# The first row fetches of a PEER layer at down tile 14 instead of 17, in a hybrid decoder trunk

### What does this kernel compute?

```python
def peer_layer(x, norm_g, w_query, sub_keys, expert_down, expert_up):
    ...
    def block(xb):
        q = (xb @ w_query).reshape(-1, PEER_HEADS, 2, PEER_DKEY // 2)
        sc = jnp.einsum('thpc,hpkc->thpk', q, sub_keys).astype(jnp.float32)
        s1, i1 = lax.top_k(sc[:, :, 0], PEER_TOPK)
        s2, i2 = lax.top_k(sc[:, :, 1], PEER_TOPK)
        cand = (s1[..., :, None] + s2[..., None, :]).reshape(-1, PEER_HEADS, PEER_TOPK * PEER_TOPK)
        top, ci = lax.top_k(cand, PEER_TOPK)
        e1 = jnp.take_along_axis(i1, ci // PEER_TOPK, axis=-1)
        e2 = jnp.take_along_axis(i2, ci % PEER_TOPK, axis=-1)
        idx = e1 * PEER_NKEYS + e2
        g = jax.nn.softmax(top, axis=-1)
        hid = jax.nn.gelu(jnp.einsum('td,thkd->thk', xb, expert_down[idx]).astype(jnp.float32))
        return jnp.einsum('thk,thkd->td', (g * hid).astype(xb.dtype), expert_up[idx])
```

### What does the change do?

Three numbers of the schedule become smaller by three: the tile of the first fetch, and with it that of the first six; the tile by which the k-th of the 60 dots in the ranking part is reckoned, and with it the tile of the fetch that refills its buffer. VectorE's own order of steps and dots, and everything from tile 73 on, stays as it is.

```diff
         def dot_tile(k):
 
             if k < ROUTE_DOTS:
-                return 19 + k * 51 // ROUTE_DOTS
+                return 16 + k * 51 // ROUTE_DOTS
             k -= ROUTE_DOTS
...
-        GATHER_DOWN_AT = [17 + k // 2 if k < DOWN_RING else after_dot(k - DOWN_RING) for k in range(P)]
+        GATHER_DOWN_AT = [14 + k // 2 if k < DOWN_RING else after_dot(k - DOWN_RING) for k in range(P)]
```

### Where does the old version spend its time?

One profiled execution on the slowest core, in us unless ns is written; L12 is line 12 of the kernel. 1 busy time (PEld: TensorE's weight loads), 2 busy tenths in 40 slices (PEclk: granted clock), 3 DMA queues, 4 the chain that ended last, 5 costly groups with the idle time before them and its releaser, 6 DMA issues.

```text
span 3197.1 us, 46510 instructions
## 1 busy us (share of the span) xinstructions
PE 3114.7 (97%) x17852; PEld 2956.4 (92%) x17852; DVE 2168.1 (68%) x3972; ACT 1366.5 (43%) x2503; POOL 1896.7 (59%) x1079
## 2 busy tenths in 40 slices
PE   7998999999999999999999999999999999999999
PEld 6766799999999999999988878999899999999999
DVE  5255247997775699999822311779967647999996
ACT  4354223336886333333333332333378853333332
POOL 4322447997656666666454653589855666666663
PEclk9998999999999999999999999999999999999999
DMA  3211237997999899999632222489879998999994
GB/s 122 79 35 39 85 103 243 322 326 276 341 335 349 325 358 355 342 360 348 229 107 93 79 93 85 142 286 323 299 275 330 343 362 319 346 354 356 345 350 171
DMA packets 260221, 801.86 MB, mean 251 GB/s; under 512 B 23968, under 2 KB 73120, under 8 KB 259488
## 3 DMA queue, kind: packets, MB, share of 16 engines
q1 hardware_dynamic: 186272, 530.41, 47.0%
q0 software_dynamic: 73728, 268.47, 22.2%
HBM read 699.17 MB, written 99.61 MB: 250 GB/s over the span
## 4 chain that ended last, share of the span: by engine, by line
PE 59%; DVE 29%; issue 5%; ACT 4%; POOL 2%; DMA 1%; DVEq 0%; ACTq 0%; POOLq 0%
PE banks L271 14%; PE banks L272 14%; PE banks L273 14%; DVE banks L1404 7%; DVE arena L1411 6%; PE banks L1213 5%; DVE weights_lo L238 3%; ACT operand_hi L1074 3%; DVE arena L1271 2%; PE banks L286 1%; PE banks L287 1%; PE banks L288 1%; DVE gathered_rows L1271 1%; POOL weights_lo L238 1%; PE banks L1181 1%
## 5 line engine op out<-in xcount | busy, mean ns | idle before, releaser
L238 POOL TENSOR_TENSOR weights_lo<-raw_ring,weights_hi 128x1024 fp32r<-128x1024 f32 x498 | 1210.5, 2431 | 879.2 <-ACT weights_hi L232 877.1
L271 PE MATMUL banks<-operand_hi,weights_hi 128*128 128x384 f32 (+1 forms) x4648 | 1600.0, 344 | 14.4 <-DVE operand_lo L1417 10.1
L272 PE MATMUL banks<-operand_lo,weights_hi 128*128 128x384 f32 (+1 forms) x4648 | 1584.9, 341 | 0.0
L273 PE MATMUL banks<-operand_hi,weights_lo 128*128 128x384 f32 (+1 forms) x4648 | 1584.8, 341 | 0.0
L271 PEld LDWEIGHTS banks<-operand_hi,weights_hi 128*128 128x128 f32 x4648 | 873.9, 188 | 42.2 <-DVE operand_lo L1417 13.3
L272 PEld LDWEIGHTS banks<-operand_lo,weights_hi 128*128 128x128 f32 x4648 | 873.9, 188 | 21.5 <-issue 1.4
L273 PEld LDWEIGHTS banks<-operand_hi,weights_lo 128*128 128x128 f32 x4648 | 873.2, 188 | 21.6
L232 ACT CAST weights_hi<-raw_ring 128x1024 fp32r<-128x1024 f32 x624 | 652.4, 1046 | 149.1 <-PE banks L273 75.1
L1074 ACT CAST operand_hi<-arena 128x384 fp32r<-128x384 f32 x256 | 130.6, 513 | 655.3 <-DVE arena L1411 649.3
L1112 ACT ACTIVATE arena<-banks 128x384 f32<-128x384 f32 x256 | 126.0, 492 | 546.4 <-PE banks L273 531.4
L1411 DVE TENSOR_TENSOR arena<-arena 128x384 f32<-128x384 f32 x256 | 319.2, 1251 | 2.5 <-DMA arena<-gate_scratch 2.5
(11 more groups left out here) (198 smaller groups left out, 2900.3 us busy)
## 6 DMA issues: line engine op xcount, KB each, us to landing
raw_ring<-weight_tiles SPq DMA_DIRECT2D x624, 512.0 KB, 5.1
gate_scratch<-arena SPq DMA_DIRECT2D x24, 2048.0 KB, 14.3
arena<-gate_scratch SPq DMA_DIRECT2D x128, 384.0 KB, 8.6
hid_scratch<-arena SPq DMA_DIRECT2D x60, 768.0 KB, 7.3
arena<-hid_scratch SPq DMA_DIRECT2D x120, 384.0 KB, 7.0
arena<-up,side POOLq DMA_INDIRECT x146, 7.9
residual<-x_t SPq DMA_DIRECT2D x2, 1024.0 KB, 6.6
arena<-key_t SPq DMA_DIRECT2D x2, 1024.0 KB, 4.8
```

Of the source, the lines that this page charges most:

```text
L238: eng.tensor_tensor(wl[:, b, :], raw[:, n % RING, :], wh[:, b, :].bitcast(F32), ALU.subtract).then_inc(done, 1)
L271: pe.matmul(out, w_hi, x_hi[:, c, :], start=start and c == 0, stop=False)
L272: pe.matmul(out, w_hi, x_lo[:, c, :], start=False, stop=False)
L273: last = pe.matmul(out, w_lo, x_hi[:, c, :], start=False, stop=stop and c == DC - 1)
```

### How long did it take before?

| | |
|---|---|
| timed runs | 3182.95, 3182.98, 3199.08 us |
| profiled execution: time, span | 3198.93 us, 3197.1 us |
| mean granted TensorE clock | 0.989 of full |
| PE busy | 3114.7 us (97%) |
| DVE busy | 2168.1 us (68%) |
| POOL busy | 1896.7 us (59%) |
| ACT busy | 1366.5 us (43%) |

### What was expected?

TensorE was taken to bound the ranking part, except where it waits for late VectorE at its end. Some 18 us summed on the profiled execution, 4 to 8 us if typical; the middle, 12 us, gave 3171 us, range 3163 to 3182.

### Did it help?

Change in run time: -0.3%.

The changed kernel takes 3179.4 us (median of 20 runs, 3178.1 to 3188.77), the kernel before 3186.07 us in the 20 runs beside it (3181.48 to 3200.1). The ratio is 0.997, 95% interval 0.996 to 0.9981. The medians differ by 6.7 us, the means by 8.4 us (3188.43 against 3179.99). The spread changed most: 7 of the 20 runs before lie above 3189 us, none of the 20 after does. The profiled execution of before is of the kind of those seven: 3198.93 us against 3179.14 us for the profiled one of after.

What follows compares the result with a forecast made beforehand.

Steps and rivals of the forecast that it cites:

- The wait that bounds: End of the ranking: TensorE, bounding the ranking part, waits there for late VectorE, 2.60 us in layer 0, 11.33 in layer 1.
- the sum: Gain on the profiled execution from both layers' waits at the ranking's end and slow clock: some 18 us.
- the slow clock: TensorE's slow clock behind the waits at the ranking's end: an estimated 1.4 us in layer 0, 2 us in layer 1.
- The typical run: The timed median lies 16 us under the profiled execution, so typical runs may lack layer 1's stall, leaving 4 to 8 us.
- the long stall of layer 1: End of layer 1's ranking: ScalarE waits 16.90 us, TensorE 11.33 us; the typical run may have little of it.
- I take the middle, a gain of 12 us: Forecast gain taken between 4 to 8 us for typical runs and some 18 us for the profiled execution.
- accidental collisions with GpSimd: Apparent reason why VectorE took 11.3 us longer for the same work in layer 1 than in layer 0.
- the 20 us of idle time: VectorE idle 20.42 us for the first fetched row, partly why it is late; 12.6 us of this would go.
- dots and refills move together, so their spacing stays: In the ranking, dots and refills shift by the same three tiles (12.6 us), so no new wait on GpSimd should appear.
- its numbers ready: First fetch, three tiles earlier, would still find the expert numbers done, with about 4 us to spare.
- nearly all: Share of layer 1's wait at the ranking's end that the 12.6 us shift covers: about 12 us, plus 2 us slow clock.
- The other side: Shifted dots meet another phase of GpSimd's splits; VectorE loses another 20 us by collisions in both layers, ending about 3195 us.

### Why the range held, and which steps of the prediction failed

**The main cause.** The kernel got faster because TensorE no longer stands still before the transposes that end the ranking (2.60 us in layer 0 and 11.33 us in layer 1 of the profiled execution of before, none after). VectorE's ranking is tied to GpSimd's program: the last dot of the ranking part comes 218.6 us after the first fetch's tile, and that place, three tiles earlier, turned a lateness of 5.6 us into some 4 us to spare (VectorE is through at 731.2 us, ScalarE takes the scores at 735.5 us). The strongest evidence is that moving the other side alone, the exponential and the transposes one tile later with every fetch in its old place, gave 3182.0 us against 3186.6, as moving fetches and dots one tile earlier gave 3180.9 against 3186.7.

**The wait that bounds.** The prediction placed the limit at the end of the ranking, read 2.60 and 11.33 us of TensorE's wait there, and expected both to go. They went: the profiled executions differ by 3198.93 - 3179.14 = 19.8 us where some 18 us had been summed. By layers, told from the start of the same high splits in both traces (687.50 and 687.27 us, 812.10 and 807.38, 2273.01 and 2269.38, 2418.54 and 2398.70), the end of the ranking cost the kernel before 4.5 us more in layer 0 and 16.2 us more in layer 1, against the 4.0 and 14 us of the sum, and 1.1 us of this came back between the two. The sum's terms for the slow clock, 1.4 and 2 us, were estimates for which it named no row. What was lost beyond the waits of 2.60 and 11.33 us is 1.9 us in layer 0, where the clock was 0.50 for some 3 us, and 4.9 us in layer 1: of these 2.2 us are TensorE's two waits for splits behind late fetches, which the sum didn't name, and 2.7 us are left for the slow clock and anything else.

**The typical run.** The prediction noted that the timed median lay 16 us under the profiled execution, and took the long stall of layer 1 for an accident that most runs lack; without it 4 to 8 us were to be won. That was so: the medians of 20 runs differ by 6.7 us. The step that failed is the next one, "I take the middle, a gain of 12 us". It averaged a rare case with the usual one, and gave 3171 us, 8 us under the measured 3179.4 us, though inside the range of 3163 to 3182 us. A median takes little from a tail: the 13 runs before that are not in it have a median of 3184.4 us, all 20 have 3186.1. The likeliest case was the usual one, some 3177 us from the 3183 us then known. The median before was also 3 us higher with 20 runs than with the first three (3186.07 against 3182.98), so the miss of 8 us is 5 us of gain that most runs didn't have to give and 3 us of a start that was too low. The range held by 2.6 us, because it took in the usual run and not because of its middle.

**What the long stall is.** The prediction called it accidental collisions with GpSimd. With GpSimd's splits cut to an eighth of their columns during the ranking, and the old schedule, the kernel took 3179.1 us, 3181.22 at most, in ten runs: no tail, no wait before the transposes. With 13 us less work for VectorE in each layer the tail went too (3188.06 us at most in 12 runs). So the tail is VectorE fallen out of step with GpSimd; the two profiles of such long executions (3198.93 us before, 3200.86 us with the first six fetches alone earlier) both have it in layer 1, 11.3 us late. Why one execution falls out of step and another doesn't was not found; only one profile of the kernel before exists, so that its usual runs have the short stall in both layers is inferred from the profiles of the kernel with less work (2.6 us of wait in each layer, 3186.83 us) and of the one with the later deadline (the same 1.28 us in each).

**What the 20 us of idle time are worth.** The prediction said VectorE is late partly because it sat idle 20.42 us for the first row. With the first six fetches alone at tile 14 the idle time fell by about 11 us in layer 0, and nothing was won: 3191.6 us against 3186.7. VectorE met the refills 6.13 us too early at the seventh row, and its last dot stood where it had. The other half alone, the refills three tiles earlier, cost 45 us (3232.2 us), since GpSimd then waited 85.0 us for dots with the splits behind it. The prediction said that "dots and refills move together, so their spacing stays", and didn't see that this was the condition of the gain.

**Three tiles.** The fetch found its numbers ready, as forecast: 3.9 us to spare in layer 0 and 6.8 us in layer 1. The shift of 12.6 us was expected to cover "nearly all" of a stretched layer 1. No such layer is in the profile after, whose two layers are alike to 0.1 us from first fetch to last dot, so this was not put to the test there. One execution in 20 took 3188.77 us; it was not profiled, so whether a late layer was in it stays open. With a shift of one tile two in 12 took some 3187 us, and the profile of one of them has no layer that is 11 us late: its last dot in layer 1 is 3 us late (2.51 us of wait), and some 3.7 us had been lost in the attention part.

**The other side.** The feared loss by a new phase against the splits (3195 us) didn't come. The shift is whole tiles, and GpSimd's splits are laid by tiles, so VectorE's operations can fall on the same places of GpSimd's program as before, and in the profiled execution did: 218.6 us before, 218.7 us after.

### What carries over to other kernels?

Idle time before a piece of work is worth something only if what paces that work moves too: here the first fetch and the refills had to move together, and either alone gained nothing or lost. When the profiled execution is far above the timed median, ask which wait is the rare one, and sum up for the usual run; a median gains what the usual run loses, and a tail shows in the spread. A deadline that is missed by a few microseconds can be tested from its other side, by moving the one who waits.

### What did the runs show of the hardware?

VectorE and GpSimd hold each other up in turns. An operation of VectorE that takes 2.29 us alone took 4.31 us when it began 0.25 us into a split of GpSimd (2.41 us), and the fetch that GpSimd issued next took 2.82 us in place of 0.95 us. The first of the two agrees with what the Trainium skill states on its page SBUF — State Buffer, in "Who interferes with whom": a VectorE instruction with two inputs from that memory contends with a GpSimd instruction that reads it, and the ports they share are an exclusive lock. The same section infers that a `tensor_tensor` of VectorE does not hold up GpSimd while it makes the descriptors (the address list) of a transfer; here the issue of an indirect fetch was held up beside one and ended 0.8 us after it, and the measurement decides.

That these collisions make a rhythm was not expected. With 13 us less work, or with the first six fetches 12.5 us earlier, VectorE's last dot of layer 0 still fell within 0.1 us of the same distance (218.5 to 218.7 us) from the tile where the kernel before has its first fetch: what it gained in one place it lost in a later collision or in a wait for a row. A second rhythm, 11.3 us longer, appeared in layer 1 of the profiled execution before. The kernel with only the first six fetches earlier had the same long wait in its layer 1 (11.36 us against 11.33). The rhythm is not the only one possible: with a shift of one tile the distance in layer 1 was 221.8 us.

After TensorE had stood still for 11.33 us the nine transposes took 2.18 us, and without a wait 1.15 us. The granted clock had fallen to 0.50 during that stall and stayed there for 4 us of work, in which matmuls followed each other every 0.32 us in place of 0.17. After a stall of 2.60 us the clock was 0.50 for some 3 us in layer 0 of three traces (transposes 1.58, 1.58 and 1.66 us); in layer 1 of the kernel with less work for VectorE the same stall left it at 1.00 (1.20 us). So a stall can cost more than its own length, and a short one doesn't always.
